# Attention spread over one more pair of half steps, and ahead of the LRU in each half

### What does this kernel compute?

```python
z = x @ w_in + b_in
q, k, v, g_attn, x_lru, g_lru = split(z)
# group A: attention of 64-frame chunks over the 2 chunks before and their own,
# with ALiBi and one learned sink for each head
s = q @ k.T * HEAD_DIM ** -0.5 - slopes * dist          # masked outside the band
m = maximum(max(s), sink)
e = exp(s - m)
o = (e / (sum(e) + exp(sink - m))) @ v
# group B: causal convolution of width 4, then the RG-LRU
xc = conv_b + sum(conv_in[:, j:j + T] * conv_w[j] for j in range(4))
r = sigmoid(block_diag(xc, w_ga) + b_ga)
i = sigmoid(block_diag(xc, w_gx) + b_gx)
a = exp(-8 * r * softplus(-lam))
h[t] = a[t] * h[t - 1] + sqrt(1 - a[t] ** 2) * i[t] * xc[t]
u = concat(o * silu(g_attn), h * silu(g_lru))
y = layer_norm(alpha * x + u @ w_out)
# D_MODEL 2048, 16 query heads and 4 key heads of 64, D_LRU 1024; also the last
# keys, values, convolution rows and LRU states are returned
```

### Which lines change?

In each half step the attention steps now stand ahead of the LRU stage. A unit is spread over one more pair of half steps. For unit n, with A and B numbered as in the step list:

| | before | after |
|---|---|---|
| scores (TensorE), bias and maxima (VectorE) | A n | A n |
| exp (ScalarE) | B n | B n |
| transposes of P and their copy (`turn`, `p_move`) | B n+1 | B n+1 |
| P times V (`values`) | A n+2, ahead of the scores | B n+2, ahead of the transposes |
| normalizing (`normed`) | A n+2 | A n+3 |
| transposes of the result and their store (`o_turn`) | B n+2, behind `turn` | B n+3, ahead of `values` and `turn` |

The sink column of P is copied to a small buffer (`psk`) by `p_move`, so that exp waits for that copy and not for `normed`. In pass 2, `pad` of the first block is issued within the layer norm of pass 1, at its last tile, and the memset of PSUM bank 5 stands behind `ck_move`.

```diff
-LAG = 2
+LAG = 3
...
     def half():
-        if lru:
-            out.append(lru.pop(0))
         if state["on"]:
             state["acc"] += natt / slots
             while state["acc"] >= 1.0 and att:
                 state["acc"] -= 1.0
                 out.append(att.pop(0))
+        if lru:
+            out.append(lru.pop(0))
...
+    psk = sb("psk", [128, 2, 4], F32)
...
                 elif kind == "A":
-                    if st[1] >= LAG:
-                        values(p, st[1] - LAG)
                     if st[1] < nun:
                         scores(p, st[1])
                 elif kind == "B":
+                    if st[1] >= 3:
+                        o_turn(p, st[1] - 3)
+                    if 2 <= st[1] <= nun + 1:
+                        values(p, st[1] - 2)
                     if 1 <= st[1] <= nun:
                         turn(p, st[1] - 1)
-                    if st[1] >= LAG:
-                        o_turn(p, st[1] - LAG)
...
                     e.wait_ge(tt_d.sem, 3 * u + 3)
                     if u >= 2:
                         e.wait_ge(tp_mm.sem, u - 1)
-                        e.wait_ge(nm_d.sem, 3 * (u - 1))
+                        e.wait_ge(pc_d.sem, u - 1)
...
-            k = nm_d.on(e.tensor_tensor(out=den[:, u % 2, :], in0=ov[:, :, 64], in1=P[:, u % 2, :, ko_ + nk], op=ALU.add))
+            k = nm_d.on(e.tensor_tensor(out=den[:, u % 2, :], in0=ov[:, :, 64], in1=psk[:, u % 2, :], op=ALU.add))
             e.wait_ge(nm_d.sem, k)
             k = nm_d.on(e.reciprocal(out=rinv[:, u % 2, :], in_=den[:, u % 2, :]))
             e.wait_ge(nm_d.sem, k)
+            e.wait_ge(pc_d.sem, u + 1)
...
             e.wait_ge(tp_mm.sem, u + 1)
             if u >= 2:
                 e.wait_ge(pv_mm.sem, u - 1)
+                e.wait_ge(nm_d.sem, 3 * (u - 1))
             if p == 1 and n < 2:
                 e.wait_ge(v_out.sem, 16 * 3)
+            e.tensor_copy(out=psk[:, u % 2, :], in_=P[:, u % 2, :, ko_ + nk])
             pc_d.on(e.tensor_copy(out=PTs[:, u % 2, :], in_=PS[:, 5, :].bitcast(BF16)))
...
-            if p == 1:
-                e.wait_ge(ysq_a.sem, 8)
-                pt_set.on(e.memset(PS[:, 5, :], 0.0))
             for st in STEPS[p]:
                 kind = st[0]
                 if kind == "pad":
-                    pad(p, st[1])
+                    if (p, st[1]) != (1, 0):
+                        pad(p, st[1])
...
                 elif kind == "ck":
                     ck_move()
+                    e.wait_ge(ysq_a.sem, 8)
+                    pt_set.on(e.memset(PS[:, 5, :], 0.0))
...
                 elif kind == "A":
-                    if st[1] >= LAG:
-                        normed(p, st[1] - LAG)
+                    if 3 <= st[1] <= nun + 2:
+                        normed(p, st[1] - 3)
                     if st[1] < nun:
                         biased(p, st[1])
...
+                if p == 0 and t == 7:
+                    pad(1, 0)
                 e.wait_ge(yev_d.sem, n)
```

More of the change, by code:

```diff
@@ L1049, in p_move @@
             u = PL.unit[(p, n)]
+            ko_, nk = keys_of(p, UNITS[p][n][1])
             e.wait_ge(tp_mm.sem, u + 1)
```

### Where does the old version spend its time?

The page is one execution under the profiler, slowest core; times in us unless marked ns, Lnnn a source line. Parts: engine busy times, 40 slices in busy tenths (PEclk is TensorE's granted clock), DMA queues, the critical chain, the costliest instruction groups (busy, mean ns, idle before and its releaser), DMA issues.

```text
span 1117.2 us, 17332 instructions; the slowest of 8 cores (1103.8 to 1117.2 us)
## 1 busy us (share of the span) xinstructions
PE 931.9 (83%) x5928; PEld 453.1 (41%) x5928; DVE 616.2 (55%) x1147; ACT 462.0 (41%) x810; POOL 66.5 (6%) x128
## 2 busy tenths in 40 slices
PE   3699979788877887998798988887777787889994
PEld 1235435334433333443344644443343343434442
DVE  2044466856767632756243548575666686616556
ACT  0155457474554702111345254637373555311111
POOL 4000000000000040000010000000000000000000
PEclk9899999999999999999799989989898898999997
DMA  9995345232322179996673122222222221396332
GB/s 115 150 164 93 67 87 95 40 55 39 54 43 39 29 136 229 230 181 224 129 117 56 34 45 40 38 39 38 39 39 38 36 41 20 67 231 229 135 113 94
DMA packets 26701, 103.06 MB, mean 92 GB/s; under 512 B 5292, under 2 KB 6316, under 8 KB 20088
## 3 DMA queue, kind: packets, MB, share of 16 engines
q0 software_dynamic: 18624, 60.33, 34.1%
q1 hardware_dynamic: 7992, 41.62, 11.1%
HBM read 144.53 MB, written 18.14 MB: 146 GB/s over the span
## 4 chain that ended last, share of the span: by engine, by line
PE 46%; DMA 16%; DVE 15%; ACT 11%; issue 10%; DVEq 1%; POOL 1%; ACTq 0%; SPq 0%; POOLq 0%
PE p_PS L517 27%; PE p_PS L683 9%; DMA yp<-s_yy 6%; DMA s_woA<-wouta 4%; DMA s_xT<-xt 3%; PE p_PS L530 3%; ACT s_P L854 2%; DVE s_nmx L1026 2%; ACT s_tA L795 2%; DVE s_ssc L1021 2%; PE p_PS L662 2%; DMA s_lnb<-lnb 2%; ACT s_gbuf L797 1%; DVE s_xc L953 1%; DVE s_ii L983 1%
## 5 line engine op out<-in xcount | busy, mean ns | idle before, releaser
L517 PE MATMUL p_PS<-s_xT,s_wb 128*128 128x512 bf16 (+1 forms) x2560 | 514.6, 357 | 24.5 <-ACT s_gA L797 7.9
L517 PEld LDWEIGHTS p_PS<-s_xT,s_wb 128*128 128x128 bf16 x2560 | 212.8, 102 | 267.5 <-issue 76.6
L683 PE MATMUL p_PS<-s_woA,s_uT 128*128 128x512 bf16 (+1 forms) x544 | 128.6, 383 | 6.2 <-DMA s_woA<-wouta 6.2
L683 PE MATMUL p_PS<-s_woB,s_uT 128*128 128x512 bf16 (+1 forms) x544 | 127.7, 382 | 3.3 <-ACT p_PS L886 3.3
L854 ACT ACTIVATE s_P<-s_ssc,s_negm 128x193 bf16<-128x193 f32 (+3 forms) x272 | 99.8, 443 | 70.0 <-DVE s_negm L1028 69.9
L886 ACT ACTIVATE p_PS<-s_yy,s_lnst 128x2048 f32<-128x2048 f32 (+1 forms) x17 | 33.5, 1972 | 212.5 <-DVE s_lnst L1174 212.5
L1168 DVE SCALAR_TENSOR_TENSOR s_yy<-s_yy,p_PS 128x512 f32<-128x512 f32 (+1 forms) x68 | 44.7, 683 | 115.5 <-PE p_PS L683 75.1
L900 DVE SCALAR_TENSOR_TENSOR s_gbuf<-s_tA,s_gbuf 128x512 f32<-128x512 f32 (+1 forms) x40 | 23.9, 598 | 113.3 <-ACT s_gbuf L797 113.0
L683 PEld LDWEIGHTS p_PS<-s_woA,s_uT 128*128 128x128 bf16 (+1 forms) x544 | 54.0, 100 | 72.4 <-issue 10.6
L795 ACT ACTIVATE s_tA<-p_PS,s_bth 128x512 f32<-128x512 f32 (+1 forms) x80 | 48.6, 607 | 83.3 <-PE p_PS L517 83.2
L683 PEld LDWEIGHTS p_PS<-s_woB,s_uT 128*128 128x128 bf16 (+1 forms) x544 | 53.6, 99 | 68.5 <-issue 6.4
(11 more groups left out here) (132 smaller groups left out, 884.6 us busy)
## 6 DMA issues: line engine op xcount, KB each, us to landing
s_wb<-win POOLq DMA_DIRECT2D x63, 512.0 KB, 5.1
s_yy<-xp SPq DMA_DIRECT2D x16, 1024.0 KB, 11.9
yp<-s_yy SPq DMA_DIRECT2D x16, 1024.0 KB, 5.7
s_woA<-wouta POOLq DMA_DIRECT2D x8, 1024.0 KB, 16.4
s_xT<-xt POOLq DMA_DIRECT2D x16, 272.0 KB, 69.7
s_xT<-xt POOLq DMA_DIRECT2D x16, 256.0 KB, 25.7
s_woB<-woutb POOLq DMA_DIRECT2D x4, 1024.0 KB, 11.3
s_wv<-wv POOLq DMA_DIRECT2D x2, 1024.0 KB, 17.4
```

Source lines behind the costliest of these rows:

```text
L517: ins = e.matmul(PS[:, b, 0:hi - lo], lhsT=w[:, k * 128:(k + 1) * 128], rhs=xT[:, k, lo:hi], start=(k == 0), stop=(k == 15))
L683: ins = e.matmul(PS[0:nr, b, :], lhsT=uT[:, k, t * 128:t * 128 + nr], rhs=rhs, start=(k == 8), stop=(k == 7))
```

### How fast was the old version?

| | |
|---|---|
| time, median of 3 runs | 1116.51 us (1115.07 to 1187.32) |
| the profiled execution's own time | 1118.29 us |
| its span, slowest core (core 2) | 1117.2 us |
| spans of all cores | 1103.8 to 1117.2 us |
| TensorE busy | 931.9 us, 83% |
| VectorE busy | 616.2 us, 55% |
| ScalarE busy | 462.0 us, 41% |
| mean granted TensorE clock | 0.944 |

### Did it help?

The kernel now needs 1.3% less time.

The kernel after took 1101.9 us (median of 4 executions, 1098.15 to 1103.38), 0.987 of the kernel before, 95% interval 0.9825 to 0.9916: about 14.6 us faster. Beside the last experiments it was timed again: 0.9838, interval 0.9806 to 0.9869.

A forecast was written before the change was run, and what follows sets the result against it. The prediction took TensorE to set the pace in attention, held up by waits for VectorE at two hand-overs. Waits 52 plus clock 18 minus new waits 15 gave 55 us gained: 1062 us, range 1030 to 1098 us.

The forecast's parts named there:

- the 87 us: TensorE's waits in attention at two hand-overs, 51.4 us before P times V and 35.6 us before the result's transposes; 52 us should go.
- The premise on the fresh products: At the second hand-over, before the result's transposes, normalizing on VectorE would no longer wait for fresh products; part of the 52 us.
- The clock term: Over the attention stretches of both passes, 40 us were lost to a granted clock below full; 18 us of them should return.
- the row of 6.12 us: Sixteen matmuls said to take 6.12 us at half speed behind hand-over waits, against 3.56 us at full speed.
- The new waits: The LRU's gates, their banks and the LRU input's evictions come later behind exp, costing some 15 us.
- The pad: Pad of pass 2 removes a 6.9 us wait, but the LRU gates' weights load ends last there; counted as 0.
- The named rival: ScalarE and VectorE so chained that the wait moves whole to LRU gates and PSUM banks; about 1115 us; 0.18 for within 2%.

### Why was the prediction wrong?

The prediction was 1062 us with a range of 1030 to 1098 us; 1101.9 us was measured, within 2% of the kernel before, to which the prediction gave a chance of 0.18. The direction was right and the size was about a quarter of what was forecast.

The main cause, shown: a hand-over is a place where TensorE waits for a result of VectorE, and its distance is the number of steps of the static list between the two. The change lengthened the distance of one hand-over (the copy of P^T, ahead of P times V) and left the next one (the normalized result, ahead of its transposes) as short as it was, and half of the stall went there. On core 2 TensorE's waits ahead of P times V went from 51.4 us to none, those ahead of the transposes of the result from 35.6 to 60.2 us. When the normalizing alone was moved half a pair earlier on VectorE, so that this second hand-over had a whole pair too, the wait fell to 4.2 us and the kernel took 1070.8 us, and 1074.4 and 1075.4 us in two executions when timed again, 21 us or more below the kernel after (ratio to the kernel before 0.9702, interval 0.9642 to 0.9762, against 0.9838, 0.9806 to 0.9869).

The step that failed is "The second wait keeps its distance of one half step, but normalizing no longer waits for fresh products. I expect 60% of the 87 us to go, 52 us." What was measured is 26.8 us on core 2 and 25.1 us in the mean of the eight cores. The premise on the fresh products was true: on core 2 VectorE stood 43.4 us for P times V ahead of normalizing before, and not at all after. It was beside the point. In the trace of after, VectorE reaches normalizing late because it is working off its own list (two LRU taps, a copy, a store and a gate stand between in the case looked at), not because it lacks products. A likely reading, not tested by itself: in the kernel before, each stall ahead of P times V let VectorE catch up for the half step that followed, and with that stall gone TensorE comes to the second hand-over with the whole lag ahead of it. That more distance at the second hand-over takes its wait away was tried.

The clock term, 18 us out of 40, is the second step that failed. It was taken from the mean granted clock of two stretches, which also counts TensorE's idle time, and the 0.97 that the prediction read for pass 1 was core 2's; core 1 had 0.94 in the same stretch of the same execution. Nor was the row of 6.12 us, which the prediction called half speed, at half speed all along: the granted clock was 0.58 over it. What the clock gave back can be worked out by adding up the granted clock over TensorE's busy time alone. Here are the two attention stretches (in each pass, from the last product of the V projection to the first of the output projection) together, in the mean of the eight cores (us):

| | before | after | normalizing early |
|---|---|---|---|
| TensorE idle | 114.4 | 97.9 | 81.5 |
| TensorE busy | 521.4 | 524.0 | 512.4 |
| of that, lost to a granted clock below full | 39.2 | 33.9 | 22.5 |
| busy without that loss | 482.2 | 490.1 | 489.9 |

So 5 us of clock did come back. But the same matmuls, spread over one more pair, kept TensorE busy for 8 us more by this sum, and busy time did not fall. With the order alone the last row is 483.0 us, with the extra pair and not the order 489.7 us, so the 8 us come with the extra pair; the prediction had no term for them, and why the new sequence costs them stays open.

Half speed behind waits is real in both kernels. Three groups of eight matmuls in the kernel after, with what stood ahead of them, core 0's timeline:

```profile
233.82 0.36 PE L610 MATMUL p_PS<-s_KT,s_QT 64*64 64x192 bf16 x8
235.46 1.89 PE L518 MATMUL p_PS<-s_xT,s_wb 128*128 128x512 bf16 x7 [1.27 <-ACT s_gA L798]
...
273.50 0.59 PE L575 MATMUL p_PS<-s_xcb,s_wg 128*128 128x512 bf16 x2 [1.40 <-ACT s_xcb L806]
275.94 3.54 PE L518 MATMUL p_PS<-s_xT,s_wb 128*128 128x512 bf16 x8 [1.84 <-ACT s_gA L798]
...
751.99 0.59 PE L575 MATMUL p_PS<-s_xcb,s_wg 128*128 128x512 bf16 x2 [1.25 <-ACT s_QT L783]
754.90 3.57 PE L518 MATMUL p_PS<-s_xT,s_wb 128*128 128x512 bf16 x8 [2.32 <-ACT s_gA L798]
```

The first starts behind a single wait of 1.27 us, and its matmuls follow one another at full speed (granted clock 1.00). The others take nearly twice as long (granted clock 0.51 and 0.50), each behind two waits with only 0.59 us of work between them, 1.40 and 1.84 us, and 1.25 and 2.32 us. The Trainium skill, in "TensorE: Matmul & The Clock Gate", section "HAM oscillation — how this bites in real kernels", says that waits between groups of matmuls make each group start at half clock. The trace agrees for the second and the third group and not for the first: not every wait does it.

The new waits, 15 us in the prediction, were of the right kind and about half the size. In the two attention stretches of core 2, all waits but the two hand-overs rose from 26.1 to 34.4 us: evictions of gates and banks, and 3.1 us for the last LRU stage ahead of the output projection. With the order alone they were 32.4 us, with the extra pair and not the order 27.8 us, so most of the rise comes from the order. The sum as measured, in the mean of the eight cores: TensorE's idle time in attention fell by 16.5 us and its busy time rose by 2.6 us, which leaves 13.9 us of the measured 14.6 us.

The pad was right at 0: issued early in the kernel before, with nothing else changed but the place of the memset, it gave a ratio of 1.0004 (0.9978 to 1.003). On core 1 its wait was replaced by waits of 3.5 us for the keys' eviction and 3.4 us for the gates' weights.

The order within the half step, which the prediction did not price by itself, was worth a ratio of 0.9959 (0.9934 to 0.9984) alone. The extra pair with the pad but without the order was worth 0.9943 (0.9912 to 0.9974). The named rival, in which the wait moves whole to the LRU's gates and banks at about 1115 us, did not come about: about half of the relieved 51.4 us came back at the neighbouring hand-over of the same unit, and 8.3 us at the gates, banks and the like.

### What carries over to other kernels?

When engines walk one static list, price each hand-over by its distance in the list against the consumer's lead over the producer, and do so for all of them at once. A stall that is relieved can come back at the next hand-over with a short distance; here 51 us went and 25 us came back next door. When that one got its pair too, 37 of the 53 us taken off there came back at waits further on, and the kernel still gained 21 us or more, from the rest and from less work at half speed. Price the clock over the engine's busy time alone, on several cores, and not from the mean clock of a stretch that holds idle time.

### What did the runs show of the hardware?

In one execution of the kernel with early normalizing, cores 2 and 3 needed 1087 to 1088 us, cores 0 and 1 of the same die 1058.3 and 1064.4 us, and the cores of the other die 1059.7 to 1070.0 us. Two windows of core 2, the same two of core 5 on the other die, and the second of core 1 (length, busy us of each engine, clock, DMA share, GB/s):

```profile
420.00:500.00 80.00, 80.00 (x372) 36.26 (x371) 47.28 (x84) 15.69 (x20) 0.00 (x0) 1.00 0.97 243
920.00:1040.00 120.00, 118.39 (x452) 48.95 (x451) 45.06 (x87) 15.62 (x19) 0.53 (x1) 0.81 0.54 162
420.00:500.00 80.00, 79.42 (x368) 36.04 (x369) 46.71 (x83) 16.36 (x22) 0.00 (x0) 1.00 0.97 246
920.00:1040.00 120.00, 118.02 (x547) 53.79 (x546) 57.97 (x106) 20.40 (x25) 0.00 (x0) 1.00 0.55 176
920.00:1040.00 120.00, 117.80 (x542) 53.31 (x541) 57.53 (x106) 20.40 (x25) 0.97 (x2) 0.99 0.55 172
```

In the output projection of pass 2 core 2 was granted 0.81 of full speed throughout, neither full nor half speed, and did 452 matmuls in the time in which core 5 did 547 and core 1, on its own die, 542. In the output projection of pass 1, just as dense, both had 1.00. The Trainium skill, in "TensorE: Matmul & The Clock Gate", section "Seeing it yourself", tells of a limiter that takes a whole die to 13/16, which is 0.81, once three of its cores run dense matmuls. The level agrees with core 2's 0.81. That it takes the whole die does not agree with core 1's 0.99 in the same window, and that it comes whenever three cores are dense does not agree with the 1.00 of the first projection, in which all cores run dense matmuls as well.
